# Where the exponentials, B's latent work and the top-k picks stand in the order of a two-layer hybrid encoder

**Profile.** How to read it: one execution, slowest core, us unless ns; L and a number is a source line. 1 busy time by engine, 2 the same in 40 slices (tenths; PEclk the granted TensorE clock), 3 DMA queues, 4 the chain that set the end, 5 groups by cost and what they waited for, 6 DMA issues and landing times. The chain is left out here.

```text
span 3338.2 us, 36695 instructions
## 1 busy us (share of the span) xinstructions
PE 2711.2 (81%) x11666; PEld 1605.0 (48%) x11666; DVE 1602.4 (48%) x3446; ACT 1118.6 (34%) x2862; POOL 460.2 (14%) x955
## 2 busy tenths in 40 slices
PE   3788777787789788999936887777778897999997
PEld 2344444455556544555423444444555564555553
DVE  0376575567684312352113775665676832223421
ACT  3233333444444412211142333343444444221111
POOL 1110121120002112110001101221200021021100
PEclk9899989898899988898958999898988999989999
DMA  6000100010100231112040001000101002311210
GB/s 215 3 7 14 47 8 6 12 52 15 28 28 12 99 128 46 56 55 79 13 160 3 7 15 48 6 6 31 33 15 30 26 13 107 126 54 40 75 59 19
DMA packets 106769, 150.14 MB, mean 45 GB/s; under 512 B 27624, under 2 KB 85864, under 8 KB 104168
## 3 DMA queue, kind: packets, MB, share of 16 engines
q1 hardware_dynamic: 106568, 147.71, 13.4%
HBM read 118.53 MB, written 32.94 MB: 45 GB/s over the span
## 5 line engine op out<-in xcount | busy, mean ns | idle before, releaser
L1002 PE MATMUL pj<-w_buf,xn_t 128*128 128x512 f32 (+5 forms) x2880 | 989.2, 498 | 89.2 <-ACT sq L1251 37.4
L1002 PEld LDWEIGHTS pj<-w_buf,xn_t 128*128 128x128 f32 x2880 | 549.9, 196 | 465.8 <-issue 300.7
L1375 DVE MAX8 top<-acc 128x8 f32<-128x512 f32 (+5 forms) x384 | 343.6, 895 | 13.2
L1378 DVE MATCH_REPLACE8 acc<-top,acc 128x512 f32<-128x512 f32 (+5 forms) x384 | 336.2, 876 | 0.0
L1336 ACT ACTIVATE probs<-probs,nmx 128x640 f32<-128x640 f32 (+7 forms) x256 | 193.9, 757 | 345.1 <-DVE nmx L1505 197.4
L1762 PE MATMUL sc<-xn_t,mi_t 128*128 128x512 f32 x576 | 298.5, 668 | 3.5 <-DVE xi L2090 1.8
L992 PE MATMUL tb<-ident,probs 128*128 128x128 f32 x1104 | 176.8, 284 | 147.5 <-ACT idxs L1324 48.2
L1762 PE MATMUL sc<-w_buf,xn_t 128*128 128x512 f32 x576 | 261.2, 600 | 0.0
L992 PEld LDWEIGHTS tb<-ident,probs 128*128 128x128 f32 x1104 | 124.6, 142 | 209.4 <-issue 133.4
L1161 ACT ACTIVATE z<-pj 128x512 f32<-128x512 f32 (+2 forms) x180 | 74.3, 413 | 424.6 <-PE pj L1002 248.9
L1024 PE MATMUL sc<-kt,qt 64*128 64x512 f32 (+7 forms) x768 | 205.7, 546 | 10.3 <-ACT kt L1161 10.1
(11 more groups left out here) (263 smaller groups left out, 3053.9 us busy)
## 6 DMA issues: line engine op xcount, KB each, us to landing
w_buf<-in_w_in SPq DMA_DIRECT2D x18, 1024.0 KB, 7.6
xt<-out_xs SPq DMA_DIRECT2D x18, 512.0 KB, 3.9
xi<-out_xs SPq DMA_DIRECT2D x18, 512.0 KB, 3.6
out_xs<-xi SPq DMA_DIRECT2D x18, 512.0 KB, 2.9
mix_scratch<-mixt SPq DMA_DIRECT2D x64, 128.0 KB, 1.8
xn_t<-in_w_out SPq DMA_DIRECT2D x2, 4096.0 KB, 14.2
w_buf<-in_w_gate SPq DMA_DIRECT2D x4, 2048.0 KB, 16.4
mi<-mix_scratch SPq DMA_DIRECT2D x16, 512.0 KB, 4.2
```

The lines of the kernel that those rows point to most:

```text
L1002: m = nc.tensor.matmul(pj[:, 0:n], xn_t[:, k, t * P:(t + 1) * P], w[:, k, col:col + n], start=k == 0, stop=k == KC - 1)
L1375: link(dve.max(top8[:, :], x))
L1378: link(dve.match_replace(x, top8[:, :], x, TAKEN))
```

**Old kernel.**

| what | value |
|---|---|
| time, median of 3 runs | 3348.89 us (3339.32 to 3349.98) |
| the profiled execution | 3340.07 us, span 3338.2 us |
| TensorE matmul busy | 2711.2 us, 81% |
| TensorE weight load busy | 1605.0 us, 48% |
| VectorE busy | 1602.4 us, 48% |
| ScalarE busy | 1118.6 us, 34% |
| GpSimd busy | 460.2 us, 14% |
| mean granted TensorE clock | 0.911 of full speed |

**Task.**

```python
z = split_columns(rms_norm(x, w['g_in']) @ w['w_in'])
y_a = chunk_band_attention(a_q, a_k, a_v, pa_k, pa_v, w['a_rel_bias'])

# B: queries and keys come from normalised latents by a second projection
cq = rms_norm(z['b_cq'], w['b_g_cq'])
qb = split_heads(cq @ w['b_w_uq'], N_HEADS)
kv = split_heads(cat(pb_ckv, b_ckv) @ w['b_w_ukv'], N_HEADS)
y_b = latent_attention(qb_nope, qb_rope, q_pos, kb_nope, kr_all, kv[..., MLA_NOPE:], k_pos)

# C: a score over all keys chooses 256 of them for each query
score = jnp.einsum('bqh,bqhk->bqk', iwb * IDX_HEADS ** -0.5, jax.nn.relu(logits))
top_val, top_idx = lax.top_k(score, k_sel)
p = masked_softmax(s, jnp.isfinite(top_val)[:, None])

# D: forgetting attention, causal, with a cumulative log forget value
s = s + jnp.moveaxis(fqb, 2, 1)[..., None] - f_kt[:, :, None, :]

mix = jnp.concatenate([y_a * silu(a_g), y_b * silu(b_g), y_c * silu(c_g), y_d * silu(d_g)], axis=-1)
x = x + mix @ w['w_out']
x = x + sigmoid(rms_norm(x, w['g_ple']) @ w['w_ple_gate']) * (p @ w['w_ple_proj'])
```

**Change tried.** Each exponential on ScalarE has a key of its own, `ex`; `sm` is left with VectorE's part. In A, D and C the exponentials of heads 0 and 1 stay where they were, the one of head 2 comes after the projections, the norms and the turn of head 1, and the one of head 3 directly after its `sm`. In B the latents are turned after the second head's maxima and before the first two exponentials and the work held over from the last step; head 1's turn and head 3's scores stand ahead of the first input projection instead of behind it, and head 3's exponential stands after the norms and the rotation of the latents. `BEHIND` goes from 14, 13, 15, 15 to 13, 13, 11, 9 for A, B, D, C: fewer index keys in each step of D, the rest of them in C's steps. No instruction is added or removed; only their order on the engines is another.

```diff
--- before.py
+++ after.py
@@ -116,7 +116,7 @@
 
 
 
-BEHIND = {A: 14, B: 13, D: 15, C: 15}
+BEHIND = {A: 13, B: 13, D: 11, C: 9}
 ROUNDS = 1
 
 
@@ -228,9 +228,6 @@
         o.append(("gate", g, t))
         turns(g, t)
 
-    def softmax(g, t, h):
-        o.extend([("sc", g, t, h), ("sm", g, t, h)])
-
     for i in range(len(PIECES[A])):
         project(A, 0, i)
     norms(A, 0, 0)
@@ -259,17 +256,15 @@
         m = TILE_ORDER[B][t + 1]
         ahead = TILE_ORDER[B][t + 2] if t + 2 < NT else None
         nx = (B, ahead) if ahead else (D, 0)
-        softmax(B, t, 0)
-        softmax(B, t, 1)
+        o.extend([("sc", B, t, 0), ("sm", B, t, 0), ("sc", B, t, 1), ("sm", B, t, 1), ("tlat", m),
+                  ("ex", B, t, 0), ("ex", B, t, 1)])
         held_over()
-        o.extend([("tlat", m), ("tp", B, t, 0), ("upq", m)])
-        softmax(B, t, 2)
-        o.extend([("upk", m), ("nsum2", m), ("rstd2", m)])
+        o.extend([("tp", B, t, 0), ("upq", m), ("sc", B, t, 2), ("sm", B, t, 2), ("upk", m), ("nsum2", m),
+                  ("rstd2", m), ("tp", B, t, 1), ("ex", B, t, 2), ("sc", B, t, 3), ("sm", B, t, 3)])
         project(*nx, 0)
-        o.extend([("tp", B, t, 1), ("nmul2", m), ("rope2", m)])
+        o.extend([("nmul2", m), ("rope2", m), ("ex", B, t, 3)])
         if nx[0] == D:
             norms(*nx, 0)
-        softmax(B, t, 3)
         o.append(("pv", B, t, 0))
         project(*nx, 1)
         if nx[0] == B:
@@ -303,7 +298,7 @@
         more = following[1] if len(following) > 1 else None
         if not nx:
             o.append(("last",))
-        o.extend([("sc", g, t, 0), ("sm", g, t, 0), ("sm", g, t, 1)])
+        o.extend([("sc", g, t, 0), ("sm", g, t, 0), ("ex", g, t, 0), ("sm", g, t, 1), ("ex", g, t, 1)])
         held_over()
         if nx:
             project(*nx, 0)
@@ -313,7 +308,7 @@
             project(*nx, 1)
         if nx and nx[0] != B:
             norms(*nx, 0)
-        o.extend([("tp", g, t, 1), ("sm", g, t, 3)])
+        o.extend([("tp", g, t, 1), ("ex", g, t, 2), ("sm", g, t, 3), ("ex", g, t, 3)])
         if nx and nx[0] != B:
             project(*nx, 1)
         elif nx:
@@ -1328,7 +1323,7 @@
                             act.wait_ge(pv_done, 4 * ordinal[("back", *a)])
                             copy(pt[:, 1, 0:256], ob[:, 0:256]).then_inc(o_copied, 1)
                             own(o_copied)
-                        elif st == "sm":
+                        elif st == "ex":
                             g, t, h = a
                             u = unit(g, t, h)
                             n = keys_of(g, t)
```

**Predicted.** The prediction took the kernel to be bound by TensorE, idle mostly waiting on ScalarE's bank evacuations; 24 + 10 + 10 + 2 - 9 = 37 us off 3348.89 gave 3312 us, between 3272 and 3348.

**After the run.** Faster: a run takes 3.1% less time than it did.

The new kernel takes 3237.13 us (median of 4 runs, 3232.45 to 3248.72) against 3344.11 us for the kernel before (3329.56 to 3349.98). The ratio is 0.9692, with a 95% interval of 0.9649 to 0.9734: by the ratio about 103 us, or 3.1%, faster (the two medians lie 107 us apart). The profiled execution took 3235.57 us.

What follows compares the result with a forecast made beforehand.

Steps and rivals of the forecast that it cites:

- the term for B's waits: In group B, TensorE's waits on the key latent's projection and the latents' copies shrink: 24 plus 10 us saved.
- the term for the clock: Over the whole kernel, denser work is granted less clock, a guess: 9 us taken back.
- the wait before the first input projection: In B, TensorE's wait for the key latent's projection to be evacuated: 24 of 37.4 us gone.
- the latents' waits: In B, waits on copies of the latents' transposes, about 42 us in two layers: 10 us counted as saved.
- The forecast's way to a slower kernel: New waits, 2 us at each of 16 C steps, 1.5 at each of 16 B steps: 3368 us; slower, chance 0.12.
- The picks: About a quarter of D's move to C, where VectorE had little to do: 2 us saved at most.
- The exponentials of A, D and C: The third exponential no longer holds up copies of the second head's turn: 10 of about 72 us in two layers.

**Why the prediction was too small.**

**The main cause.** The gain comes from the new order of group B. With that order alone the kernel took 3245.4 us against 3337.75 (ratio 0.9706); with all the rest of the change and B's old order it took 3314.5 us. ScalarE takes its list in order. In B's old order it waited for VectorE's row maxima, 67.0 us in one layer's B, and in part of that time full PSUM banks that TensorE needed back stood behind the exponential in its list: in one step TensorE waited 3.61 and 2.95 us for two such banks. In the new order ScalarE's wait for the maxima is 0.6 us. The new order puts the latents' copies ahead of the exponentials, and gives TensorE a probability turn and a score tile to do before it needs the projection bank. TensorE's idle time in B's window, from the turn back of A's last result to that of B's last, fell from 75.0 to 36.1 us in the first layer and from 75.0 to 36.3 in the second. The direction was forecast rightly, and so was the place of the gain; the forecast was 3312 us with a range down to 3272, and the measured time was 3237 us. What failed was the size of the term for B's waits and the sign of the term for the clock.

**The waits of B were counted too low.** The forecast took 24 of 37.4 us off the wait before the first input projection and 10 of 42 us off the latents' waits: 34 us in both layers. The traces show 78 us (38.9 and 38.7). That reckoning fell short in these places:

- The wait before the projection went almost wholly, from 18.7 to 0.6 us in the first layer's B, so 36 us in both against 24.
- The work that was moved left a wait behind. B's probability turns had waited 11.2 us a layer for the copies of index scores; that was 5.3 us with head 1's turn and head 3's scores moved ahead of the projection, and 2.9 us in the new kernel. Only the wait at the place that the work was moved to had been priced. With this move alone the kernel took 3287.1 us, some 54 us less than before.
- The exponentials' delay counted for nothing in B in the forecast. It shortened B by 7.2 us a layer when added to the moved work, though the timed runs could not tell the two kernels apart (3286.1 us).

The latents' early turn was sized about right as a wait: with it alone the waits on the latents' copies went, 20 us a layer, and as forecast most of that came back as waits on the exponentials, which rose from 1.1 to 15.2 us. That leaves about 6 us a layer, or 12 in both, against 10 forecast. The timed gain of this part alone was larger, some 20 us (13 to 28).

Run alone in the first layer, the moved turn and scores took 27.7 us off B's window, the early latents 17.9, and the late exponentials 7.2 on top of the former. That is 52.8 us of the 58.5 that the whole order takes off it.

The forecast's way to a slower kernel is seen in the traces as well. It put 24 us on B's probability turns, which would wait for exponentials, and these waits did grow by 14.7 us in one layer's B; it put 32 us on C, and C became 19.6 us longer in the first layer and 22.6 in the second. B's other waits fell by more than both.

**The clock had the wrong sign.** The forecast took 9 us back for a lower clock under denser work. The same 11,666 matmuls took 2678.1 us instead of 2711.2, so 33 us were gained; of the 67 us by which the sum of 37 missed the change of about 104 in the profiled spans, this term is 42 and the idle time 25. TensorE's clock has two levels, 1.2 and 2.4 GHz, and the granted clock of a stretch tells how much of each there was. In B's window it was the higher, by and large, the less idle time there was. Nearly the same work is done there in every kernel (1086 to 1098 matmuls; first layer but for the last row):

| kernel | idle us | busy us | granted clock |
|---|---|---|---|
| before | 75.0 | 250.2 | 0.91 |
| budgets alone | 66.4 | 247.3 | 0.92 |
| all but B's order | 66.5 | 241.7 | 0.94 |
| latents early | 64.6 | 242.7 | 0.93 |
| turn and scores moved | 56.8 | 240.8 | 0.93 |
| turn and scores moved, exponentials late | 50.9 | 239.4 | 0.93 |
| B's whole order alone | 37.4 | 229.3 | 0.96 |
| the new kernel | 36.1 | 233.8 | 0.94 |
| the new kernel, second layer | 36.3 | 224.7 | 0.97 |

The Trainium skill, page "TensorE: Matmul & The Clock Gate", Part 1, says that "the default state is throttled, and activity releases the throttle". The table agrees with it in its direction. Where parts or the whole of B's new order took idle time out, each microsecond took 0.4 to 0.7 us of busy time with it (16.4 for 38.9 and 22.3 for 38.7 in the two layers of the new kernel, 7.5 for 10.4 with the latents early). The relation is loose: rows with the same idle time differ by 5.6 us (66.4 and 66.5) and by 9.1 us (36.1 and 36.3) in busy time. That the shorter waits caused the higher clock was not tested by itself; no run changed the clock without changing the waits or the order.

**The clock also moves without a reason in the order of that place.** Two kernels that differ only in A's, D's and C's exponentials ran 16 identical matmuls of B, after identical matmuls and waits in the ten microseconds before, in 10.15 us and in 7.13 us. The same holds for whole stretches. Here are the profiled executions, one for each kernel: the windows of the four groups (from A's first turn back to C's last) added over both layers, and the stretches behind them, which the edits leave alone but for a few index scores in the first.

| kernel | groups, us | tail of the first layer, us | last stretch, us |
|---|---|---|---|
| before | 2002.1 | 662.7 | 514.7 |
| the new kernel | 1895.9 | 661.2 | 516.9 |
| B's whole order alone | 1897.8 | 665.5 | 524.5 |
| all but B's order | 1971.3 | 661.2 | 520.0 |
| turn and scores moved | 1951.3 | 655.6 | 524.8 |
| turn and scores moved, exponentials late | 1938.1 | 665.6 | 524.4 |
| latents early | 1979.2 | 665.5 | 524.4 |
| budgets alone | 2005.5 | 663.1 | 524.6 |

Each of the two stretches moves by 10 us, and nearly all of that is TensorE's busy time (550.17 against 541.42 us in the first, 469.79 against 460.09 in the last). Of the 13 us that the late exponentials took off the groups, 10 were lost again in the first of the two; whether the timed runs, which cannot tell these two kernels apart, lost them in the same way is not shown. In the groups alone the two halves of the change take off 104.3 and 30.8 us and the whole 106.2: there they overlap, and on top of B's order the rest of the change gives next to nothing. The same page of the Trainium skill, in the same part, says that the place of the ramp, where the clock steps up, depends on where in the monitor's cycle the work happens to fall; the pair of 10.15 and 7.13 us is what that would look like, though nothing here shows the cycle.

**The picks.** The forecast gave 2 us for moving them from D to C, since VectorE had little to do there. With the budgets alone the kernel took 10 us more (ratio 1.0029, 1.0011 to 1.0046). C became 21.7 us longer in the first layer, and A, B and D together 21.4 shorter; in both layers the groups took 3.4 us more, and most of the profiled loss, 9.9 of 16.1 us, lies in the last stretch, where no work was moved. In the new kernel C's first three steps took about 6.7 us more each. The waits of TensorE there, over 62.8 us (total, times, longest), and one of them in the timeline:

```profile
PE tb L987 <- POOL qk L1574: 17.0, 3, 6.3
```
```profile
978.31 0.90 PE L987 MATMUL tb<-ident,qk 128*128 128x128 f32 x3 [5.37 <-POOL qk L1574]
```

Before, the waits on the rotated queries and keys (POOL qk) in these steps came to 0.4 us. The next tile's norm and gains on VectorE stand behind two rounds of picks, 2.5 us each, and the rotation behind them, so TensorE waits. The forecast went by a stretch in the middle of C, where VectorE worked 14.5 of 50 us. But of the 20 picks that moved into C of the first layer 15 landed in its first three steps and 5 in the fourth: VectorE's work there went from 16.6 us in 42.7 to 52.5 us in 62.8, 36 us more where only 26 were free. The granted clock in these steps fell from 1.00 to 0.86.

**The exponentials of A, D and C.** They were put at 10 us. On top of the new budgets and with B's old order they gave 34 us by the timed runs (3314.5 against 3347.9 us), and 34 us in the group windows too, some of it clock, as the pair of 10.15 and 7.13 us shows. They were not run with the old budgets, so what they would give there stays open, and so does why they give next to nothing, together with the budgets, once B's order is new.

**What to carry to other kernels.**

Where an engine empties the banks that another one fills, look at what stands ahead of each evacuation in its order. An instruction that waits for a third engine, put before an evacuation, makes its wait that of the filling engine as well; move the evacuation ahead of it, or give the filler other ready work. When work is moved into a gap, price the wait that it leaves behind as well as the one that it fills. When background work is moved, add up what the receiving steps will hold and set it against their length; the busy share of a longer stretch does not show where the work lands.

**What the runs showed of the hardware that was not expected.**

TensorE's busy time for the same matmuls is not a constant of the kernel: 2678.1 us in the new kernel, 2711.2 before and 2724.5 with the budgets alone, at mean clocks of 0.915, 0.911 and 0.906. A stretch of some 500 us behind the groups, with the same 1,666 matmuls in the same order, took from 514.7 to 524.8 us over the eight kernels. Differences of some 10 us in the whole (0.3%) can thus come from a place that the edit leaves alone, so a small edit is better judged by the windows and waits of the steps that it changes together with the timed whole than by either of them only.
